# Attention values with the probabilities as weights, a denominator column beside V, and transposes behind each group

## The diff under test

In a value matmul the 128x128 block of probabilities is now the weight, and 65 columns of V pass: 64 of one head and a column of ones, whose sum is the denominator. The output has queries on partitions, in 4 blocks of 66 columns in bank 4 and 4 in bank 5, and each pair of head and query tile has a matmul of its own. The separate matmuls with ones are gone. VectorE takes reciprocals of four denominators (A adds the sink first) and multiplies each half into OTM; the Ln and Exp on ScalarE are gone. A new item Turn transposes a group by four matmuls with the identity into bank 6 or 7, and ScalarE (A, C) or VectorE (B) copies it to OT. Filler and Turn share banks 6 and 7. V is stored with 66 columns for each head and tile, the column of ones set by GpSimd. The scores of A and C still use 64 rows of the array for each head; the unused halves of KA, and parts of those of C, are set to zero by GpSimd (ZeroA, ZeroC).

```diff
-Values = namedtuple("Values", "sid stage l p n s g m parts ob obn dbn")
-Norm = namedtuple("Norm", "gid stage l p g m ob obn db dbn sid part")
+Values = namedtuple("Values", "sid stage l p n s g m parts gid first bn ends")
+Norm = namedtuple("Norm", "gid stage l half bn")
+Turn = namedtuple("Turn", "gid stage l p g m bank bn")
...
+    def open(self):
+        b = min((b for b in (6, 7) if b != self.open_bank), key=lambda b: self.closed[b])
+        self.open_bank = b
+        return b, self.bank(b)
+    def close(self, b):
+        self.clock += 1
+        self.closed[b] = self.clock
+        self.open_bank = None
...
     def values(self):
         if self.held is None:
             return
-        v, fin = self.held
+        v = self.held
         self.held = None
         self.put(v)
-        if fin is not None:
-            self.put(fin(0))
-            self.pend.append([fin(1), fin(2)])
+        for half in v.ends:
+            self.put(Norm(v.gid, v.stage, v.l, half, v.bn[half]))
+        if 1 in v.ends:
+            self.pend.append([False, True, v])
     def settle(self):
         keep = []
         for f in self.pend:
-            self.put(f.pop(0))
-            if f:
+            if f.pop(0):
+                v = f[0]
+                kept = self.open_bank
+                b, bn = self.open()
+                self.put(Turn(v.gid, v.stage, v.l, v.p, v.g, v.m, b, bn))
+                self.close(b)
+                self.open_bank = kept
+            else:
                 keep.append(f)
         self.pend = keep
...
+    def group(self):
+        self.gid += 1
+        return self.gid - 1, (self.bank(4), self.bank(5))
     def a_steps(self, l):
         steps = []
         for m in range(NT):
-            ob = 4 + self.turn("ob", 2)
-            obn = self.bank(ob)
-            dbn = self.bank(6)
+            gid, bn = self.group()
             js = [m] if m == 0 else [m - 1, m]
             for j in js:
                 sid, *banks = self.step()
-                fin = self.group_end("A", l, 0, 0, m, ob, obn, dbn, sid) if j == m else None
-                steps.append((Score(sid, "A", l, 0, 0, 0, m // 4, m, GS, ((j, 0, 0, GS),), *banks),
-                              Values(sid, "A", l, 0, 0, 0, m // 4, m, ((j, 0, 0, GS, j == js[0]),), ob, obn, dbn), fin))
+                steps.append((Score(sid, "A", l, 0, 0, 0, m // 4, m, GS, ((j, 0, 0, 0),), *banks),
+                              Values(sid, "A", l, 0, 0, 0, m // 4, m, ((j, 0, 0, 3),), gid, j == js[0], bn,
...
+                left = len(sets) - 1 - k
+                ends = (0,) if early and left == 1 else (1,) if early and left == 0 else (0, 1) if left == 0 else ()
...
+        self.put(ZeroA(0, None))
...
-    VB = [RR[:, o + 8192:o + 10240] for o in SETO]
-    AO = 10240
+    VB = [RR[:, o + 8192:o + 10304].rearrange("p (a c) -> p a c", c=66) for o in SETO]
+    AO = 10304
     QA = RR[:, AO:AO + 8192].rearrange("p (c t) -> p c t", c=4)
-    KA = RR[:, AO + 8192:AO + 10240]
-    VA = RR[:, AO + 10240:AO + 12288]
+    KA = [RR[:, AO + 8192 + i * 2048:AO + 10240 + i * 2048] for i in range(2)]
+    VA = RR[:, AO + 12288:AO + 14400].rearrange("p (a c) -> p a c", c=66)
+    ACV = [PSA[:, (4 + h) * GS:(4 + h) * GS + 264].rearrange("p (a c) -> p a c", c=66) for h in range(2)]
...
-                        i = mm(e, PS[base + hh][:, 0:GS], KA[HS[hh], tl(j)], QA[HS[hh], :, tl(it.m)], False, True, True)
+                        i = mm(e, PS[base + hh][:, 0:GS], KA[hh][HS[hh], tl(j)], QA[HS[hh], :, tl(it.m)], False, True, True)
...
-                            i = mm(e, PS[base + hh][:, off:off + wd], QK[it.s][2][HS[hh], tl(j)],
+                            i = mm(e, PS[base + hh][:, off:off + wd], QK[it.s][2 + hh][HS[hh], tl(j)],
...
             elif t is Values:
                 w.wait_ge("exp", it.sid)
-                w.wait_ge("ones")
-                if it.parts[0][4]:
-                    bank(it.ob, it.obn)
-                pp = it.sid % 4
-                for (j, off, a, b, first) in it.parts:
+                if it.first:
+                    begun = set()
+                pp = (it.sid % 4) * 1024
+                for (j, off, m0, m1) in it.parts:
                     if it.stage == "A":
                         w.wait_ge("kept", (it.l, "A", 0, 5, j // 4))
-                        v = VA[:, tl(j)]
+                        v = VA
                     else:
                         w.wait_ge("kept", (it.l, it.stage, it.p, 2, j // 4))
-                        v = VB[it.s][:, tl(j)]
-                    for hh in range(2):
-                        pr = PTF[:, pp * 1024 + hh * GS + off:pp * 1024 + hh * GS + off + b - a]
-                        i = mm(e, PS[it.ob][HS[hh], a:b], v[:, HS[hh]], pr, first, False, True)
-                i.then_inc(*s_val.up(("values", it.sid)))
-                if it.parts[0][4]:
-                    bank(6, it.dbn)
-                for (j, off, a, b, first) in it.parts:
-                    for hh in range(2):
-                        pr = PTF[:, pp * 1024 + hh * GS + off:pp * 1024 + hh * GS + off + b - a]
-                        i = mm(e, PS[6][HS[hh], a:b], onesb[:, 0:64], pr, first, False, True)
-                i.then_inc(*s_den.up(("den", it.sid)))
+                        v = VB[it.s]
+                    for k in range(m1 - m0 + 1):
+                        for hh in range(2):
+                            qt = m0 + k - 4 * it.g
+                            half, a = (hh, k) if it.stage == "A" else (qt // 2, qt % 2 * 2 + hh)
+                            if half not in begun:
+                                bank(4 + half, it.bn[half])
+                            o = pp + hh * GS + off + k * 128
+                            i = mm(e, ACV[half][:, a, 0:65], PTF[:, o:o + 128], v[:, 2 * j + hh, 0:65],
+                                   half not in begun, True, True)
+                            begun.add(half)
+                i.then_inc(*s_val.up(("values", it.sid), *[("acc", it.gid, half) for half in it.ends]))
+            elif t is Turn:
+                w.wait_ge("const")
+                w.wait_ge("normed", it.gid, 0)
+                w.wait_ge("normed", it.gid, 1)
+                bank(it.bank, it.bn)
+                for c in range(4):
+                    i = mm(e, PS[it.bank][:, c * 128:(c + 1) * 128], OTM[:, it.gid % 2, c * 128:(c + 1) * 128], identb[:, :],
+                           True, True)
+                i.then_inc(*s_turn.up(("turned", it.gid)))
...
-            elif t is Norm:
-                ri = it.gid % 2
-                if it.part == 0 and it.stage != "A":
-                    w.wait_ge("den", it.sid)
-                    if it.gid > 1:
-                        w.wait_ge("ot", it.gid - 2)
-                    e.activation(out=RD[:, ri, :], in_=PS[6][:, :], func=AF.Ln).then_inc(
-                        *s_rcp.up(("log den", it.gid), ("bank", 6, it.dbn)))
-                elif it.part == 1:
-                    if it.stage == "A":
-                        w.wait_ge("den sink", it.gid)
-                        e.activation(out=RD[:, ri, :], in_=RD[:, ri, :], func=AF.Ln).then_inc(*s_rcp.up(("log den", it.gid)))
-                    w.wait_ge("log den", it.gid)
-                    e.activation(out=RD[:, ri, :], in_=RD[:, ri, :], func=AF.Exp, scale=-1.0).then_inc(
-                        *s_rcp.up(("recip", it.gid)))
+            elif t is Turn and it.stage != "B":
+                w.wait_ge("turned", it.gid)
+                if it.l > 0:
+                    w.wait_ge("x kept", 1 if it.stage == "A" else 3)
+                if it.stage == "A":
+                    i = e.activation(out=OT[0][:, :, tl(it.m)], in_=PS[it.bank].rearrange("p (c q) -> p c q", c=4), func=AF.Copy)
+                else:
+                    i = e.activation(out=OT[2][:, it.p, sl(it.g)], in_=PS[it.bank][:, :], func=AF.Copy)
+                i.then_inc(*s_ota.up(("bank", it.bank, it.bn), ("ot done", it.l, 0 if it.stage == "A" else 2)))
...
+                        i = e.tensor_copy(out=VA[:, 8 * it.g:8 * it.g + 8, 0:64], in_=ps.rearrange("p (a d) -> p a d", d=64))
...
             elif t is Norm:
-                ri = it.gid % 2
-                if it.part == 0 and it.stage == "A":
-                    w.wait_ge("den", it.sid)
+                ring = it.gid % 2
+                den = ACV[it.half][:, :, 64]
+                rcp = RCP[:, ring, it.half, :]
+                w.wait_ge("acc", it.gid, it.half)
+                if it.stage == "A":
                     w.wait_ge("expsink")
-                    if it.gid > 1:
-                        w.wait_ge("ot", it.gid - 2)
-                    e.tensor_tensor(out=RD[:, ri, :].rearrange("p (h q) -> p h q", h=4),
-                                    in0=PS[6][:, :].rearrange("p (h q) -> p h q", h=4),
-                                    in1=expsink[:, it.l * 4:it.l * 4 + 4].unsqueeze(2).to_broadcast([128, 4, 128]),
```

(195 more changed lines are left out.)

## The computation

```python
def sliding_window_sink_attention(q, k, v, sinks):      # A: 2 previous chunks of 64 + own, 8 heads on 2 kv heads
    scores = einsum('bnqkgd,bnskd->bnkgqs', qc, kb) * (dh ** -0.5)
    scores = where(valid, scores + alibi, NEG_INF)
    probs = softmax(concatenate([scores, sink_col], axis=-1), axis=-1)[..., :-1]
    out = einsum('bnkgqs,bnskd->bnqkgd', probs, vb)

def forgetting_attention(q, k, v, f_logit):             # B: causal
    sc = einsum('bqhd,bshd->bhqs', qb, k) * scale
    sc = sc + cq[..., :, None] - cum[:, :, None, :]     # running sum of log sigmoid(f)
    sc = where(kpos <= qpos, sc, NEG_INF)
    out = einsum('bhqs,bshd->bqhd', softmax(sc), v)

def chunked_relpos_attention(q, k, v, rel_table):       # C: 8 previous chunks of 64 + own
    sc = einsum('bqhd,bshd->bhqs', qc, kc) * scale + bias
    out = einsum('bhqs,bshd->bqhd', softmax(sc), vc)

def hybrid_mixer(h, ...):
    y = einsum('bskw,kwd->bskd', stack([o_a, o_b, o_c]), w_branch)
    merged = sum(sigmoid(gates) * y, axis=2)
    return einsum('bsd,de->bse', merged, w_out)
```

## Baseline

| | before |
|---|---|
| median of 3 runs | 2722.88 us (2721.32 to 2723.8) |
| profiled execution, its own time | 2722.36 us |
| span in its profile, slowest core | 2720.8 us (cores 2715.5 to 2720.8) |
| PE busy | 2616.9 us, 96% |
| PE weight loads busy (overlapping) | 1199.2 us, 44% |
| ACT busy | 982.8 us, 36% |
| DVE busy | 956.8 us, 35% |
| POOL busy | 276.1 us, 10% |
| chain that ended last | PE 91%, DMA 3%, ACT 2%, DVE 2%, issue 2% |
| two attention stretches, about | 200 to 680 us and 1500 to 2060 us |

### Its profile

How to read it: one execution, slowest core, us unless ns; L and a number is a source line. 1 busy time by engine, 2 the same in 40 slices (tenths; PEclk the granted TensorE clock), 3 DMA queues, 4 the chain that set the end, 5 groups by cost and what they waited for, 6 DMA issues and landing times.

```text
span 2720.8 us, 42448 instructions; the slowest of 8 cores (2715.5 to 2720.8 us)
## 1 busy us (share of the span) xinstructions
PE 2616.9 (96%) x16192; PEld 1199.2 (44%) x16192; DVE 956.8 (35%) x1423; ACT 982.8 (36%) x1326; POOL 276.1 (10%) x338
## 2 busy tenths in 40 slices
PE   3899999999999999999989999999999999999998
PEld 1434444554444444444433344455444444444443
DVE  2552222224445423232264322122344462232326
ACT  2466665562223410101244666655422243101012
POOL 2410000000001200000130100000000020000002
PEclk8999999999999999999999999999999999999999
DMA  9204321212225353433331001021122243222223
GB/s 211 46 16 74 50 36 21 61 19 35 36 36 140 50 90 55 70 63 63 86 110 29 16 14 21 17 56 30 24 36 35 41 117 62 39 39 39 40 31 124
DMA packets 66516, 148.09 MB, mean 54 GB/s; under 512 B 6592, under 2 KB 19456, under 8 KB 64272
## 3 DMA queue, kind: packets, MB, share of 16 engines
q0 software_dynamic: 55712, 99.76, 23.9%
q1 hardware_dynamic: 10608, 45.61, 4.8%
HBM read 228.12 MB, written 16.97 MB: 90 GB/s over the span
## 4 chain that ended last, share of the span: by engine, by line
PE 91%; DMA 3%; ACT 2%; DVE 2%; issue 2%; POOL 0%; DVEq 0%; ACTq 0%; POOLq 0%
PE ps L654 72%; PE ps L653 19%; DMA sb_WS<-wada 1%; DMA sb_WS<-win 1%; ACT sb_PT L885 1%; ACT sb_HT L863 0%; DVE sb_TMPF L958 0%; DVE sb_XT L949 0%; DVE sb_RD L1033 0%; DVE sb_XT L1082 0%; DVE sb_W L977 0%; DMA sb_WS<-wfi 0%; POOL sb_W L1118 0%; DVE sb_W L979 0%; ACT sb_TMPF L844 0%
## 5 line engine op out<-in xcount | busy, mean ns | idle before, releaser
L654 PE MATMUL ps<-sb_HT,sb_WS 128*128 128x512 bf16 (+1 forms) x5760 | 1310.6, 381 | 28.8 <-DMA sb_WS<-win 11.2
L654 PEld LDWEIGHTS ps<-sb_HT,sb_WS 128*128 128x128 bf16 (+1 forms) x5760 | 550.8, 98 | 700.9 <-issue 66.9
L885 ACT ACTIVATE sb_PT<-ps 128x1024 bf16<-128x1024 f32 x454 | 464.5, 1024 | 367.9 <-PE ps L653 363.7
L654 PE MATMUL ps<-sb_W,sb_WS 128*128 128x512 bf16 x1920 | 418.0, 379 | 0.6 <-DVE sb_W L1089 0.6
L916 ACT ACTIVATE sb_TMPF<-ps 128x512 f32<-128x512 f32 x176 | 104.8, 598 | 693.3 <-PE ps L654 693.3
L1089 DVE TENSOR_TENSOR sb_W<-ps,sb_TMPF 128x512 bf16<-128x512 f32 x176 | 121.4, 692 | 481.8 <-PE ps L654 469.0
L654 PEld LDWEIGHTS ps<-sb_W,sb_WS 128*128 128x128 bf16 x1920 | 187.5, 98 | 226.7 <-issue 1.6
L653 PE MATMUL ps<-sb_W 128*128 128x512 bf16 (+7 forms) x1212 | 256.1, 337 | 0.0
L910 ACT ACTIVATE sb_TMPF<-ps 128x512 f32<-128x512 f32 x192 | 114.8, 598 | 376.0 <-PE ps L654 372.6
L1082 DVE SCALAR_TENSOR_TENSOR sb_XT<-ps,sb_modT,sb_XT 128x512 f32<-128x512 f32 x256 | 186.5, 749 | 154.1 <-PE ps L654 153.5
L653 PE MATMUL ps<-sb_PT,sb_W 128*64 128x512 bf16 (+3 forms) x1212 | 197.0, 351 | 11.0 <-ACT sb_PT L885 8.9
(11 more groups left out here) (67 smaller groups left out, 1376.0 us busy)
## 6 DMA issues: line engine op xcount, KB each, us to landing
sb_WS<-wada POOLq DMA_DIRECT2D x48, 512.0 KB, 9.1
sb_WS<-wfi POOLq DMA_DIRECT2D x44, 512.0 KB, 6.6
sb_WS<-wmg POOLq DMA_DIRECT2D x48, 384.0 KB, 5.1
sb_XT<-x SPq DMA_DIRECT2D x8, 2048.0 KB, 18.7
sb_WS<-win POOLq DMA_DIRECT2D x60, 256.0 KB, 4.5
sb_WS<-wfo POOLq DMA_DIRECT2D x24, 512.0 KB, 6.1
xs<-sb_XT SPq DMA_DIRECT2D x4, 2048.0 KB, 6.4
sb_XT<-xs SPq DMA_DIRECT2D x4, 2048.0 KB, 17.9
```

Source lines behind the costliest of these rows:

```text
L654: return e.matmul(o, lhsT=l_, rhs=r_, start=st, stop=sp)
L885: i = e.activation(out=PTF[:, pp * 1024:(pp + 1) * 1024], in_=PSA[:, base * GS:(base + 2) * GS], func=AF.Exp)
```

## On the chip

The kernel now needs 3.2% less time.

The changed kernel takes 2635.87 us (median of 4 runs, 2635.41 to 2636.95) against 2722.88 us for the kernel before beside it (median of 3): ratio 0.9682, 95% interval 0.9663 to 0.9701, 87 us less.

A forecast was written before the change was run, and what follows sets the result against it. TensorE was taken as the bound: 261 us go, 147 us of new matmuls and 26 of transposes come, net 88 less; waits give back 19 and memsets 4, so 65 less: 2,656 us, range 2,622 to 2,700.

The forecast's parts named there:

- TensorE bounds the kernel, so the sum is TensorE's: Whole kernel: TensorE holds 91% of the chain that ended last and is almost always busy in both attention stretches.
- 65 columns with new weights go at about 30 ns: Value matmuls: weight loading hides behind the columns, about 30 ns each; 3,792 of them with switches take 147 us.
- The rival in which such a matmul costs 61 ns: New value matmuls cost 61 ns at 65 columns too, nothing is saved, 2,772 us; chance of slower 0.09.
- 0.55 us a step become 0.31: Values with denominators, eight blocks a full step: 0.31 us includes 0.07 for the switch; 474 steps, 261 us become 147.
- Transposes add 26 us: TensorE, after the values: 384 transposes of 128 columns for the 96 groups add some 26 us.
- Waits for accumulators, 0.2 us for each of 96 groups, 19 us: Without a second buffer, a group's first values wait for the previous group's reciprocal and product: 0.2 us each, 19 us.
- Two memsets ahead of the first weights cost 4 us: Before the first weight load: two memsets of up to 1.8 us each stand ahead, 4 us in all.
- The copies on ScalarE are off the path: ScalarE: the Ln and Exp that leave are off the path, as are the copies replacing them; no time counted.

## Looking back

### Why the prediction was right, and which terms were mis-sized

The change made the kernel 87 us faster because TensorE, which sets the end, no longer passes the probabilities by a weight of ones and no longer goes over from matmuls on the whole array to matmuls on half of it and back for the values. Most of the ones matmuls alone are worth 67 us: the old kernel with the ones kept at only 96 of 494 steps took 2655.76 us. Waits for the accumulators (the PSUM banks in which the values are summed) took back a good part: with VectorE's chain of sink, reciprocal and product, which frees them, cut to one copy, the new kernel took 2587.27 us instead of 2635.87.

Point by point, each step of the prediction in short:

- "TensorE bounds the kernel, so the sum is TensorE's": right. It has 91% of the chain that ended last before, 87% after.
- "65 columns with new weights go at about 30 ns", judged from 128 columns and from one column: right, eight take 0.25 us, 31 ns each. The rival in which such a matmul costs 61 ns, and the kernel 2,772 us, is out. The Trainium skill (TensorE: Matmul & The Clock Gate, Back-to-back issue gap) gives N / 2.4 + 2.5 ns for an isolated matmul, by which 65 columns would take 30 ns, an estimate; it warns that streams with weight loads are slower, 81 ns at 128 columns. The trace shows 32 matmuls of 128 columns with new weights in 1.79 us, 56 ns each, so the warning doesn't hold here.
- "0.55 us a step become 0.31", for values with denominators: mis-sized, too small a gain. The old step's 0.55 us hold the passage from 64-column matmuls back to the whole array; the prediction kept 0.07 us for it in the new kernel too, where a step takes 0.25. And it missed the passage on the way in: the same 32 matmuls of filler (pieces of projections placed ahead of the values) hold the array 1.89 us when half-array values follow, 1.79 when whole-array values do. In sum about 180 us go, not 114: 0.30 us on 474 full steps and 0.10 us on the some 390 steps whose values followed whole-array work.
- "Transposes add 26 us": right, four take 0.23 us, 96 groups 22 us (at the 61 ns read for one matmul of 128 columns, 384 would have come to 23).
- "Waits for accumulators, 0.2 us for each of 96 groups, 19 us": mis-sized, too small. TensorE's idle time in the attention stages rises from 26.4 to 76.2 us, and some 15 us more are busy time of the same matmuls, about 12 of them (an estimate) through a lower clock. The estimate named half of a 690 ns product per half and small operations ahead of it, and put 0.2 us on all of them: reciprocal, product and the gap between them make 0.7 us for each half in B and C, and the chain can stand behind two copies of the filler (1.41 us). With one copy in place of the chain idle time falls by 30 us and busy time by 15, and 46 us of idle time stay, 20 more than before the change. In A, where a group has only two steps, this eats the whole gain: A is 7.5 us longer in all.
- "Two memsets ahead of the first weights cost 4 us": not so. The first attention stage starts at 115.6 us instead of 116.4 on the slowest cores.
- "The copies on ScalarE are off the path": right, the waits of TensorE don't name them.

The terms as measured, -180 + 22 + 50 + 15 = -93 us, against -94 us in the six stages; the rest of the kernel is 8 us longer on the slowest core (about 3 us by the medians of all cores), at granted clocks of 0.98 or 0.99 in places where it was 0.99 or 1.00, and why it fell there was not tried. The errors in the passages and in the waits went opposite ways, so the total came out nearer than its parts.

That the passages are a cost of the array's halves, and not of the instruction that follows, was shown on the scores: with those of A and C over the whole array, which passes 43 us more of columns, the kernel took 2631.2 us, no more than with the halves side by side. The Trainium skill (TensorEngine Tiling (Array Packing), Tiling Modes) says that changing the tiling mode drains TensorE; the trace agrees in that going over costs 0.10 us each way.

Keys of C in two tiles double a copy on VectorE, and the chain stands behind it: with them copied once as before, and without the zeroing on GpSimd that the second tile wanted, the two C stages were 6 us shorter. What a second set of accumulators would give was not tried.

### What to carry to other kernels

Price a pair of half-array matmuls with the way in and the way out, read from the starts of the matmuls ahead and behind, and not from their own rows: at two matmuls per visit the passages can eat all that running side by side saves. A column of ones beside the moving operand gives row sums almost for nothing once the probabilities are the weights. When an accumulator loses its second buffer, price the whole chain that frees it, with the gaps between its operations and what stands ahead of it in the engine's queue.

### What the runs showed of the hardware

A passage between whole-array and half-array matmuls took 0.10 us in each direction, with 64 columns of weights (values) as with 64 rows (scores). From 64-row scores straight to 64-column values it took as long: before the change, such values started 316 ns after the start of a pair of score matmuls of 512 columns; whole-array matmuls of 512 columns start 216 ns apart. Loading 128x128 weights for every matmul was hidden down to 31 ns a matmul.

The granted clock was 0.94 and 0.96 in the two A stages after the change, mean of stretches at 1.2 and at 2.4 GHz, where TensorE idled 12.7 and 13.1 us; it was 1.00 in both with the short chain, where it idled 3.7 and 3.9 us. The same matmuls then took 61.6 instead of 68.2 us of busy time in the first. Idle time alone didn't decide: with the scores over the whole array the clock was 0.98 in the second A stage, where TensorE idled 13.0 us.
